# Splitting every weight load of a decoder step into 4096-byte descriptors

## What was changed

Each chunk's load is issued with a limit on the last dimension of its descriptors. A row of 8192 bytes then becomes two descriptors of 4096 bytes, where it was one. The number of loads, their order, buffers, semaphores and waits stay.

```diff
                     half, first, tiles = F2_TAIL[c - C_TAIL]
                     dst = dst[:, 0:D // 2 * tiles].rearrange("p (k e) -> p k e", k=tiles)
                     src = a["w_f2_tail"][half, first:first + tiles].rearrange("k p e -> p k e")
-                sp.dma_start(dst, src).then_inc(raw_in[c % RING], 16)
+                sp.dma_start(dst, src, max_dma_last_dim=4096).then_inc(raw_in[c % RING], 16)
```

## The program it belongs to

```python
h = jnp.einsum('bsd,de->bse', x, w_in)                  # 2048 -> 9984
pa = oa @ w_oa ; pb = ob @ w_ob
mix = (sigmoid(ga) * pa + sigmoid(gb) * pb) @ w_out     # 2048 -> 2048
h = layer_norm(ALPHA * x + mix, ln1_g, ln1_b)
gate, up = jnp.split(h @ w_ffn_in, 2, axis=-1)          # 2048 -> 2 x 5632
f = (silu(gate) * up) @ w_ffn_out                       # 5632 -> 2048
y = layer_norm(ALPHA * h + f, ln2_g, ln2_b)
```

## The kernel as it stood

| | |
|---|---|
| measured, median of 3 | 868.26 us (857.49 to 873.34) |
| profiled execution | 855.54 us, span of its slowest core 853.8 us |
| spans of the 8 cores | 846.3 to 853.8 us |
| TensorE busy | 658.8 us, 77% of the span |
| hardware queue (SyncE's loads) | 38060 packets, 256.31 MB, 91.4% of 16 engines |
| software queue (GpSimd's) | 2416 packets, 13.98 MB, 6.3% |
| all packets | 40503, of which 10442 under 8 KB |
| first feed-forward load, issue to landing | 33.4 us (median of 128) |

### Profiler output for the unedited kernel

How to read it: one execution, slowest core, us unless ns; L and a number is a source line. 1 busy time by engine, 2 the same in 40 slices (tenths; PEclk the granted TensorE clock), 3 DMA queues, 4 the chain that set the end, 5 groups by cost and what they waited for, 6 DMA issues and landing times.

```text
span 853.8 us, 6229 instructions; the slowest of 8 cores (846.3 to 853.8 us)
## 1 busy us (share of the span) xinstructions
PE 658.8 (77%) x2740; PEld 228.9 (27%) x2740; DVE 53.7 (6%) x159; ACT 39.9 (5%) x78; POOL 36.9 (4%) x83
## 2 busy tenths in 40 slices
PE   5999949677589999999979766666767677566670
PEld 1333213222134455733323111111111122111110
DVE  0010000000000320001020000000000000000002
ACT  0001000000000210000111000000000000000000
POOL 2007000000000200000000000000000000000010
PEclk9999979799999978599988999999999999999995
DMA  8999999999999999899999999999999999999995
GB/s 268 337 335 298 330 228 322 290 279 274 305 289 337 322 323 337 278 316 342 346 341 325 339 350 344 322 340 347 345 320 346 345 343 329 341 345 347 335 277 143
DMA packets 40503, 270.70 MB, mean 317 GB/s; under 512 B 5283, under 2 KB 7486, under 8 KB 10442
## 3 DMA queue, kind: packets, MB, share of 16 engines
q1 hardware_dynamic: 38060, 256.31, 91.4%
q0 software_dynamic: 2416, 13.98, 6.3%
HBM read 269.27 MB, written 12.09 MB: 330 GB/s over the span
## 4 chain that ended last, share of the span: by engine, by line
DMA 53%; PE 42%; another core or an unknown queue 1%; DVE 1%; issue 0%; SPq 0%
PE bank L707 41%; DMA raw<-in_w_f 39%; DMA raw<-in_w_pairs 11%; DMA raw<-in_w_f_tail 3%; PE bank L710 1%; DVE U L686 0%; DVE STATS L675 0%; DVE X L692 0%; DVE Y L692 0%; SPq L316 0%; DVE VAR L682 0%; DVE MV L677 0%; DVE RSTD L691 0%; DVE MU L680 0%
## 5 line engine op out<-in xcount | busy, mean ns | idle before, releaser
L707 PE MATMUL bank<-raw,X1T 128*64 128x512 f32 x704 | 175.0, 628 | 76.1 <-DMA raw<-in_w_f 76.0
L707 PE MATMUL bank<-raw,XA 128*64 128x512 f32 (+3 forms) x480 | 173.6, 596 | 22.3 <-DMA raw<-in_w_pairs 22.2
L707 PE MATMUL bank<-raw,XQ 128*64 128x512 f32 x416 | 138.2, 670 | 25.5 <-DMA raw<-in_w_pairs 25.5
L707 PE MATMUL bank<-raw,HT 128*64 128x512 f32 x352 | 86.4, 606 | 46.5 <-DMA raw<-in_w_f 43.6
L707 PEld LDWEIGHTS bank<-raw,X1T 128*64 128x64 f32 x704 | 45.2, 140 | 197.0 <-DMA raw<-in_w_f 134.3
L707 PEld LDWEIGHTS bank<-raw,XA 128*64 128x64 f32 (+1 forms) x480 | 57.6, 163 | 127.8 <-issue 93.0
L707 PEld LDWEIGHTS bank<-raw,XQ 128*64 128x64 f32 x416 | 33.1, 149 | 90.5 <-issue 55.9
L707 PEld LDWEIGHTS bank<-raw,HT 128*64 128x64 f32 x352 | 25.3, 137 | 107.2 <-issue 102.8
L372 POOL DMA_DIRECT2D out_new_c<-in_c x21 | 10.2, 489 | 621.9 <-DMA raw<-in_w_f_tail 472.7
L707 PE MATMUL bank<-raw,MIXT 128*64 128x512 f32 x128 | 30.5, 600 | 0.0
L707 PE MATMUL bank<-raw,OAT 128*64 128x512 f32 x64 | 28.3, 594 | 0.0
(11 more groups left out here) (193 smaller groups left out, 221.4 us busy)
## 6 DMA issues: line engine op xcount, KB each, us to landing
raw<-in_w_f SPq DMA_DIRECT2D x128, 1024.0 KB, 33.4
raw<-in_w_pairs SPq DMA_DIRECT2D x40, 1024.0 KB, 43.3
raw<-in_w_gates SPq DMA_DIRECT2D x32, 1024.0 KB, 27.8
raw<-in_w_out SPq DMA_DIRECT2D x16, 1024.0 KB, 14.6
raw<-in_w_merge SPq DMA_DIRECT2D x12, 1024.0 KB, 18.3
out_new_c<-in_c POOLq DMA_DIRECT2D x16, 511.0 KB, 8.7
raw<-in_w_kvqa SPq DMA_DIRECT2D x8, 768.0 KB, 37.9
raw<-in_w_f_tail SPq DMA_DIRECT2D x3, 1024.0 KB, 35.1
```

The lines of the kernel that those rows point to most:

```text
L707: return nc.tensor.matmul(out, lhsT, rhs, start=start, stop=stop, **kw)
```

## A guess before measuring

Transfers, nearly all weight chunks, were taken to bound about half the time (453 us), their rate set by memory. From 868 us, less some 3 us for the tail's better rate, it predicted 865 us, between 842 and 882 us.

## On the chip

Slower: a run takes 1.7% more time than it did.

With the weight rows split in two, the kernel is slower by 1.7%: 870.58 us, median of 10 runs (868.57 to 883.75), against 856.46 us for the kernel before on the same chip (10 runs), ratio 1.0169 with a 95% interval of 1.0153 to 1.0185. That is under the 2% that a verdict of slower needs, but clear of the noise: 0.0169 × 856.46 = 14.5 us. The median of 868.26 us given before the prediction came from three runs of which two were disturbed; the ratio uses undisturbed runs alone.

The account below looks back on a forecast made before the run.

Parts of the forecast that it names:

- 3 us faster: Whole kernel: 868 us, less some 3 us if a little of the tail's better rate holds elsewhere.
- The rate looks set by the memory, not by the descriptors.: Weight transfers: short rows are no slower, judged from the tail's 2.88 us per MB against 3.12 us per full-row chunk.
- 2.88 us per MB: End of the weight loads: the tail's 4 MB, already in rows of 4096 bytes, came 11.52 us later.
- 453 us: DMA share of the chain of waits, 53% of the span; at the tail's pace 8%, 35 us, would go.
- The rival for a slower kernel: Busy DMA engines: doubled descriptors cost a little each; at 322 GB/s 25 us more, 893 us; slower by over 2% 0.14.
- The shorter queue: Issuing engine: limited descriptors, so some 5 MB fit instead of 10; loads land about 17 us after issue, DMA stays busy.

## Review

### Why the prediction was wrong

The prediction was 865 us and no real difference, within a range of 842 to 882 us. The time of 870.58 us lies in that range, but the kernel is slower by 1.7%, clear of the noise. That it lies near 865 us is luck: the prediction took 3 us off a median of 868.26 us from three runs, and ten runs of the kernel before have a median of 856.46 us. The change was put at 3 us faster and measured 14.5 us slower.

**The main cause.** Each added descriptor takes about 9 ns of a DMA engine's time, and these engines are busy for 98% of the span. In the packet records an undisturbed packet of 8192 bytes takes 309 ns, two of 4096 take 318 ns. The change adds 30720 packets, 1920 for each engine; at 9 ns that is 17.3 us, and 14.5 us were measured. With four descriptors a row, 5696 more for each engine, the kernel took 908.27 us against 860.57 us, a loss of 46.4 us (5.4%). With the split in the feed-forward weights alone, 1024 more for each engine, it lost 7.4 us. The loss goes with the number of descriptors.

**The step that failed: "The rate looks set by the memory, not by the descriptors."** It took full DMA engines as a sign of a full memory, which would take up a small cost per descriptor, and so the sum of the prediction put that cost at nothing. Were that so, the stalls in the packets (what a packet's mean time holds above its undisturbed time) would have shrunk by what the descriptors added. They did not: about 75 ns for 8192 bytes before, about 76 ns after. A packet's time here is its fixed part, its bytes and its stalls, and on engines that are almost never idle all three count. From 560 to 780 us the eight cores moved 340 to 342 GB/s before and 331 to 334 after, at the same busy share of 1.00.

**The evidence behind it was taken at the wrong place.** The last 4 MB before had rows of 4096 bytes and came at 2.88 us per MB, against 3.12 us for full rows, and the prediction read that as a sign that short rows are no slower. After the change the rows ahead are 4096 bytes as well; they come at 3.18 us per MB and the last 4 MB at 2.83 us. So on the slowest core the end is faster with one row size too, and the 2.88 us said nothing of short rows. It was also one value out of a scatter: over the eight cores the last 4 MB took 2.62 to 3.10 us per MB before. The prediction itself named a possible reason for a faster end, other cores ending there; no run tested it.

**How much of the span it touches.** The prediction counted 453 us, the DMA share of the chain of waits. That chain shows who ended the last waits; the engines themselves were busy for 836 of 853.8 us, and time added to them is mostly paid: 14.5 us of the 17.3 us. The split ahead of the feed-forward part alone, much of it where TensorE ends the waits, cost 8.6 us (ratio 1.0061 to 1.0138). Which stretch ahead of the feed-forward part lost the time stays open, since no profile of the kernel before was taken on that chip.

**The rival for a slower kernel was right in kind.** It was named as a little engine time for each descriptor, and priced at 25 us from a 15 us window at 322 GB/s. That window was scatter: before the change the eight cores show 311 to 351 GB/s in it, and after it the slowest core shows 330. The packet records of the kernel before held the true price, 9 ns, in the packets of 8192 bytes (309 ns), of 4096 bytes (159 ns) and of 4 bytes (9 ns).

**The shorter queue: harmless, as said, but its size was off.** The prediction read the issues as a queue that holds a fixed number of descriptors, so that loads would land after 17 us. They landed after 22.9 us instead of 33.4, and with four descriptors a row after 17.6 us. At the 3.2 and 3.3 us that a load took there, that is some 7 loads of 256 descriptors and some 5 of 512, so the number was not fixed; what bounds it stays open. With rows of 8192 bytes and at most seven loads outstanding they landed after 21.8 us, and the kernel took 854.33 us against 854.48 us (ratio 0.9970 to 1.0014). So the loss is not due to fewer bytes in flight.

The Trainium skill, page "DMA: Bandwidth & Descriptors", section "Why small descriptors are slow (HBM only)", says that the DMA engine's internal bus has a fixed cost for each packet, of about 3 cycles. The trace agrees that there is a fixed cost, but measures 9 ns for it. At 850 MHz, the clock that the Trainium skill gives on the same page, section "Where 436 GB/s comes from", 3 cycles are an estimate of 3.5 ns by that page; the measurement is larger, and it decides. That section of the Trainium skill gives a port 32 bytes a cycle at 850 MHz, an estimate of 27.2 GB/s by that page; the trace agrees, as the records give (8192 - 4096) bytes in 309 - 159 ns, 27.3 GB/s.

### What to carry to other kernels

Where the DMA engines are busy throughout, count descriptors as well as bytes: in the four runs here that added descriptors, the number that one engine got, times the fixed 9 ns of a packet, came to the measured loss within 25%. Read that fixed part from the packets' undisturbed times (the commonest ones) at two sizes, and check whether the stalls shrink, before taking the memory as the limit. A rate read over the last 4 MB of a kernel, or in a window of 15 us, need not be the rate of its steady part: compare the cores first.

### What the runs showed that was not expected

- A DMA packet has a simple price: 9, 84, 159 and 309 ns for 4, 2048, 4096 and 8192 bytes, undisturbed. That is about 9 ns and 75 ns for each 2048 bytes. A split of 8192 bytes into rows of 4096, far from small, still costs 3% of the undisturbed time (9 of 309 ns).
- The stalls for 8192 bytes were 73 to 77 ns with one packet, 71 to 78 ns with two and 80 to 84 ns with four, over the cores and runs, so they gave back little or nothing of the added time.
- Of 12 buffers, seven loads in flight were enough for the whole rate, 341 GB/s.
- With rows of 4096 bytes the GpSimd queue's transfers landed sooner beside the weights, one load of 256 KB after 13.0 us instead of 22.2, and by 200 us the queue had moved no more than before (7.6 against 7.7 MB).
